# Early modulation weights loaded as rows of both parts, ahead of the first projection weights

### Which function is being tuned?

```python
s_lat = jax.nn.silu(c)
s_ctx = jax.nn.silu(c_ctx)[None]
for l in range(DEPTH):
    mx = jnp.split((s_lat @ w_mod[l] + b_mod[l])[:, None, :], 6, axis=-1)
    mc = jnp.split((s_ctx @ w_mod[l] + b_mod[l])[:, None, :], 6, axis=-1)
    hx = rmsnorm(x, g_mix[l]) * (1 + mx[1]) + mx[0]
    hc = rmsnorm(xc, g_mix[l]) * (1 + mc[1]) + mc[0]
    px = jnp.split(hx @ w_in[l], split_at, axis=-1)     # q, k, v, gate, ... each a group of columns
    pc = jnp.split(hc @ w_in[l], split_at, axis=-1)
    ...   # linear attention, neighbourhood attention with a bias table from na_rpb, convolution
    ...   # output projection, then a mixture of experts with 1024 x 1024 weights
```

### Which lines change?

The two early parts are loaded together: load `n` brings one 8 KB row piece per partition (columns of parts 0 and 1 of one `w_mod` row), 1 MB each, eight loads in a row. TensorE multiplies both parts as each load lands, part 1 into the old accumulator and part 0 into a second one (`psum[3]`), 8 matmuls per load. The q/k weights are issued behind all eight. GpSimd writes the bias table of layer 0 only when the last of the eight has landed. VectorE forms both rows before the first columns are taken, and the splits of the first two weight blocks stand inside the loop over the feature blocks, on ScalarE and VectorE, instead of ahead of it.

```diff
--- before.py
+++ after.py
@@ -350,6 +350,10 @@
             at = 2 + seq.index((ml, part)) % 2
             return [rows[:, at, i * MW:(i + 1) * MW] for i in range(3)] + [at]
 
+        def mod_sum(ml, part):
+
+            return (psum[3] if (ml, part) == MOD_EARLY[1] else macc)[:, 0:MW]
+
         def mod_before(ml, part):
 
             seq = [x for seq in [MOD_EARLY] + [mod_late(l) for l in range(DEPTH)] for x in seq]
@@ -611,23 +615,21 @@
                     (slot[:, 0:2 * D].rearrange("p (k n) -> p k n", k=2),
                      io["w_mod"][l, u * 256:(u + 1) * 256, part * D:(part + 1) * D].rearrange("(p k) n -> p k n", k=2))])
 
-            def early_load(m):
-                part = MOD_EARLY[m][1]
-                for u in range(MU):
-                    sp.dma_start(early_slot(m * MU + u).rearrange("p (k n) -> p k n", k=2),
-                                 io["w_mod"][0, u * 256:(u + 1) * 256, part * D:(part + 1) * D].rearrange("(p k) n -> p k n", k=2)
-                                 ).then_inc(*dma(f"early{m * MU + u}"))
+            def early_load(n):
+                u, k = divmod(n, 2)
+                sp.dma_start(early_slot(n), io["w_mod"][0, u * 256:(u + 1) * 256, 0:2 * D].rearrange("(p k) n -> p k n", k=2)[:, k, :]
+                             ).then_inc(*dma(f"early{n}"))
 
             for s, src in enumerate((io["x"], io["ctx"])):
                 sp.dma_start(xres[:, 2 * s:2 * s + 2, :], src.rearrange("b (t p) d -> p (b t) d", p=P)).then_inc(*dma(f"xin{s}"))
-            early_load(0)
+            for n in range(KD):
+                early_load(n)
             for l in range(DEPTH):
                 w = io["w_in"][l]
                 cols = {"v": C_V, "gate": C_GATE, "nq": C_NQ, "nk": C_NK, "nv": C_NV}
 
                 if l == 0:
                     dense_load(("in", l, "qk"), wide(w[:, C_QK:C_QK + UW]))
-                    early_load(1)
 
                 def last_unit(slot, w=w):
                     return [(slot[:, 0:KD * 256].rearrange("p (k n) -> p k n", k=KD),
@@ -800,6 +802,8 @@
                 for h in range(NH):
                     pool.dma_start(tb[7 * h:7 * h + 7, 48:79], io["na_rpb"][l, h, 4:11, :]).then_inc(*dma("tb", l))
                 pool.wait_ge(*past("tb", l))
+                if l == 0:
+                    pool.wait_ge(*past(f"early{KD - 1}"))
                 pool.dma_start(bass.AP(toep, l * 42 * GRID_W * P, [[GRID_W * P, 42], [P, GRID_W], [1, P]]),
                                tb[:, :].rearrange("p (a n) -> p a n", a=1).to_broadcast([42, GRID_W, P])
                                ).then_inc(*dma("toep", l))
@@ -992,11 +996,13 @@
                     for t in range(NT):
                         did(act.copy(xT0[:, 0:4, t * P:(t + 1) * P],
                                      full("xt", t, 0)[:, :].rearrange("p (k n) -> p k n", k=4)), "w_act", "xt", t, 0)
-                    sub_high(0)
-                    sub_high(1)
                     for kk in range(KD):
                         act.wait_ge(*past("h1col", kk))
                         did(act.copy(hTh[:, kk, :], xT0[:, kk, :]), "ht_hi", l, kk)
+                        if kk == 0:
+                            sub_high(0)
+                        if kk == 3:
+                            sub_high(1)
                 else:
                     sub_high(0)
                     sub_high(1)
@@ -1331,7 +1337,7 @@
                 row, bias_, gain, at = mod_rows(ml, part)
                 dve.wait_ge(*past(f"mbias{at}", ml, part))
                 dve.wait_ge(*past("w_full", "mod", ml, part, u))
-                did(dve.tensor_tensor(row, macc[:, 0:MW], bias_, ALU.add), "w_dve", "modp", ml, part)
+                did(dve.tensor_tensor(row, mod_sum(ml, part), bias_, ALU.add), "w_dve", "modp", ml, part)
                 own()
                 if part in (1, 4):
                     dve.wait_ge(*past(f"mgain{at}", ml, part))
@@ -1355,11 +1361,11 @@
 
             def mod_columns(m):
 
-                for u in range(MU):
-                    mod_out(*MOD_EARLY[m], u)
                 b = full("mcol", m)[:, 0:2 * P].rearrange("p (i g q) -> p i g q", i=2, g=4)
                 did(dve.tensor_copy(mcol[:, m, :, :].rearrange("p (g i) s -> p i g s", g=4), b[:, :, :, 0:2]), "w_dve", "mcol", m)
 
+            for ml, part in MOD_EARLY:
+                mod_out(ml, part, MU - 1)
             mod_columns(0)
             for l in range(DEPTH):
                 def sub_low(n):
@@ -1428,8 +1434,6 @@
                         dve.wait_ge(*past("ht_hi", l, kk))
                         did(dve.tensor_tensor(hTl[:, kk, :], xT0[:, kk, :], hTh[:, kk, :].bitcast(F32), ALU.subtract), "ht_lo", l, kk)
 
-                    sub_low(0)
-                    sub_low(1)
                     mod_columns(1)
                     own()
                     for t in range(NT):
@@ -1441,6 +1445,10 @@
                                 *(("h1col", kk) if s_ else ()))
                         if kk:
                             low(kk - 1)
+                        if kk == 1:
+                            sub_low(0)
+                        if kk == 5:
+                            sub_low(1)
                     low(KD - 1)
                     mark("rows_used", l, "mix", 1)
                 else:
@@ -1862,13 +1870,8 @@
 
             def mod_unit(ml, part, u):
 
-                if (ml, part) in MOD_EARLY:
-                    n = MOD_EARLY.index((ml, part)) * MU + u
-                    pe.wait_ge(*past(f"early{n}"))
-                    w = early_slot(n)
-                else:
-                    pe.wait_ge(*landed("mod", ml, (part, u)))
-                    w = slabs(("mod", ml, (part, u)))
+                pe.wait_ge(*landed("mod", ml, (part, u)))
+                w = slabs(("mod", ml, (part, u)))
                 if u == 0 and mod_before(ml, part):
                     pe.wait_ge(*emptied("modp", *mod_before(ml, part)))
                 for k in range(2):
@@ -1885,9 +1888,16 @@
                         mm = pe.transpose(b[:, kk * P:(kk + 1) * P], hT[:, t * D + (4 * c + kk) * P:t * D + (4 * c + kk + 1) * P], ident)
                     full(mm, "xt", t, c)
 
+            for kk in range(KD):
+                pe.wait_ge(*past(f"early{kk}"))
+                for ml, part in MOD_EARLY:
+                    for g in range(4):
+                        at = part * D + g * MW
+                        mm = pe.matmul(mod_sum(ml, part)[32 * g:32 * g + 32, :], scol[:, kk, :], early_slot(kk)[:, at:at + MW],
+                                       start=kk == 0, stop=kk == KD - 1)
+                    if kk == KD - 1:
+                        full(mm, "mod", ml, part, MU - 1)
             for m, (ml, part) in enumerate(MOD_EARLY):
-                for u in range(MU):
-                    mod_unit(ml, part, u)
                 b = take(pe, "mcol", m)
                 pe.wait_ge(*past("modrow", ml, part))
                 row = mod_rows(ml, part)[0]
```

### What did one profiled run look like?

How to read it: one execution, slowest core, us unless ns; L and a number is a source line. 1 busy time by engine, 2 the same in 40 slices (tenths; PEclk the granted TensorE clock), 3 DMA queues, 4 the chain that set the end, 5 groups by cost and what they waited for, 6 DMA issues and landing times.

```text
span 1955.0 us, 50509 instructions
## 1 busy us (share of the span) xinstructions
PE 1694.5 (87%) x21852; PEld 1088.9 (56%) x21852; DVE 504.9 (26%) x1019; ACT 318.5 (16%) x678; POOL 169.2 (9%) x292
## 2 busy tenths in 40 slices
PE   3999999793999997999995599997499898997983
PEld 2789577342566664566652488574355464554641
DVE  2353666635000000000000744664400000000002
ACT  2232322210000000000000433421010000000001
POOL 4300001000000000000000430000000000000000
PEclk7999899895999999999998699898699999999996
DMA  9732344750299999699999593349189999999994
GB/s 341 161 127 65 98 154 143 269 234 22 87 381 391 391 408 410 257 363 404 381 401 362 161 237 130 120 163 368 41 323 407 407 410 408 408 406 414 404 407 166
DMA packets 122248, 548.96 MB, mean 281 GB/s; under 512 B 18322, under 2 KB 46244, under 8 KB 73028
## 3 DMA queue, kind: packets, MB, share of 16 engines
q1 hardware_dynamic: 91092, 487.87, 63.6%
q0 software_dynamic: 16720, 47.55, 8.8%
q10 hardware_dynamic: 14368, 12.59, 2.1%
HBM read 518.90 MB, written 29.05 MB: 280 GB/s over the span
## 4 chain that ended last, share of the span: by engine, by line
PE 68%; DMA 16%; DVE 8%; SPq 3%; ACT 2%; issue 2%; ACTq 0%; POOL 0%; DVEq 0%; POOLq 0%
PE ps L2211 25%; DMA arena<-in_w_down 13%; PE ps L2226 12%; PE ps L1941 6%; PE ps L2121 4%; PE ps L1933 4%; PE ps L2021 3%; PE ps L1876 2%; PE ps L2191 2%; PE ps L1989 2%; PE ps L2012 1%; DMA arena<-in_w_mod 1%; PE ps L2199 1%; DMA arena<-in_w_gate 1%; SPq L617 1%
## 5 line engine op out<-in xcount | busy, mean ns | idle before, releaser
L2211 PE MATMUL ps<-arena 128*32 128x256 f32 x11264 | 636.5, 383 | 46.4 <-DMA arena<-in_w_gate 25.0
L2211 PEld LDWEIGHTS ps<-arena 128*32 128x32 f32 x11264 | 359.6, 111 | 307.9 <-DMA arena<-in_w_gate 36.1
L2226 PE MATMUL ps<-arena 128*32 128x256 f32 x5632 | 329.7, 384 | 23.2 <-DMA arena<-in_w_down 17.1
L2226 PEld LDWEIGHTS ps<-arena 128*32 128x32 f32 x5632 | 179.3, 111 | 149.8 <-issue 33.1
L1834 DVE TENSOR_TENSOR arena<-arena,ps 128x256 f32<-128x256 f32 x88 | 33.1, 418 | 775.4 <-ACT arena L1153 775.4
L1153 ACT ACTIVATE arena<-ps 128x256 f32<-128x256 f32 x88 | 29.0, 381 | 530.8 <-PE ps L2211 530.8
L1828 DVE COPY arena<-ps 128x512 f32<-128x512 f32 x46 | 31.8, 692 | 238.7 <-PE ps L2191 238.7
L883 POOL COPY idx<-idx 64x1 int32 x44 | 7.8, 177 | 937.7 <-PE ps L2191 937.7
L1165 ACT COPY arena<-ps 128x256 f32<-128x256 f32 x88 | 28.5, 376 | 360.5 <-PE ps L2226 360.5
L2121 PE MATMUL ps<-dring,arena 128*128 128x512 f32 x192 | 84.7, 602 | 2.2 <-ACT arena L1125 2.2
L1371 DVE TENSOR_TENSOR sub_lo<-dring,sub_hi 128x768 fp32r<-128x768 f32 (+2 forms) x49 | 50.5, 1033 | 122.3 <-ACT sub_hi L951 122.2
(11 more groups left out here) (294 smaller groups left out, 1691.3 us busy)
## 6 DMA issues: line engine op xcount, KB each, us to landing
arena<-in_w_gate SPq DMA_DIRECT2D x128, 1024.0 KB, 11.8
arena<-in_w_up SPq DMA_DIRECT2D x128, 1024.0 KB, 13.0
arena<-in_w_down SPq DMA_DIRECT2D x128, 1024.0 KB, 17.0
dring<-in_w_mod SPq DMA_DIRECT2D x40, 1024.0 KB, 5.5
dring<-in_w_in SPq DMA_DIRECT2D x12, 1536.0 KB, 12.1
yd<-arena ACTq DMA_DIRECT2D x176, 64.0 KB, 7.7
arena<-in_w_mod SPq DMA_DIRECT2D x8, 1024.0 KB, 18.7
rows<-modd POOLq DMA_DIRECT2D x16, 512.0 KB, 6.6
```

The costliest lines, as they stand in the source:

```text
L2211: mm = pe.matmul(psum[j][32 * g:32 * g + 32, at:at + QW], xT3[:, kk, 32 * j:32 * j + 32], w[:, c * D + g * QW:c * D + (g + 1) * QW], start ...
L2226: mm = pe.matmul(psum[3 + j][32 * g:32 * g + 32, 0:QW], gT4[:, j, c, 32 * m:32 * m + 32], w[:, c * D + g * QW:c * D + (g + 1) * QW], start ...
```

### How fast was the old version?

| what | us |
|---|---|
| time, median of 3 (range) | 1954.52 (1954.39 to 1955.28) |
| the profiled execution's own time / its span | 1956.84 / 1955.0 |
| TensorE busy, share of the span | 87% |
| bias table: issued, then issue to landing | 24.96, then 16.3 |
| q/k weights: the cast that waited for them starts | 29.12 |
| VectorE's first scale and shift of a feature block | 48.69 |
| VectorE per feature block (scale and shift twice / low part) | 0.65 / 0.60 |
| first matmul of the first projection job | 50.95 |

### What happened to the run time?

The kernel needs nearly the same time, 0.41% less.

The changed kernel takes 1947.93 us (median of 7 executions, 1944.57 to 1951.27) beside 1954.5 us of the kernel before (7 executions, 1952.85 to 1956.93). The ratio is 0.9959 with a 95% interval of 0.9944 to 0.9974, so 5 to 11 us less (the quotient of the two medians alone is 0.9966). The profiled execution took 1944.67 us, its span is 1942.8 us.

What follows compares the result with a forecast made beforehand. Prediction: memory waits bound the kernel until about 60 us, then TensorE work; 9.8 us earlier landing minus 1.9 for subtractions minus about 0.6 for late q/k weights saves 7.3 us, 1954.5 to 1947.2 us, range 1942.5 to 1951.5 us.

Steps and rivals of the forecast that it cites:

- Two things leave the way of the last early load, the q/k weights and the table: Early loads: the 1.57 MB q/k weights and the 1.38 MB bias table go from ahead of the last one.
- The last early load lands near 35.3 us: Early loads: 12.4 MB needed, the missing 4.2 MB at about 380 GB/s, so the last landing comes 9.8 us earlier.
- the sum: The prediction's arithmetic: 12.4 MB until the last early landing; then 9.8 minus 1.9 minus about 0.6, 7.3 us saved.
- Behind it, fewer matmuls against more sums and transposes: even: After the last early load: 8 matmuls replace 16, 1 us less; three sums and four transposes, about 1 us more.
- The q/k weights land near 40 us and then hold the loop: VectorE's column loop: q/k weights land last, near 40 us, split halves ready about 42 us, possibly holding the loop.
- The loop ends near 51 us; 7.3 us saved: VectorE's column loop: started at 39 us or held to 42 us, it ends near 51 instead of 58.35 us.
- the 0.6 us for the late q/k weights: Head of the kernel: about 0.6 us of the gain lost because the q/k weights now land last.
- The 1.9 us for the two subtractions in the loop: VectorE's column loop: about 9.7 us, to which the two subtractions inside it add 1.9 us.
- The shift reaches the end nearly whole, so 1947.2 us: TensorE work from 58.35 us on has hardly a gap, so an earlier start carries through: 1954.5 - 7.3 = 1947.2 us.
- The strongest way to a slower kernel: Table writes hold the q/k weights to about 51 us, loop ends near 61, kernel about 1957 us; chance of slower 0.04.

### Why was the prediction right, and which of its steps missed?

The main cause of the gain is the order of transfers. Before the change, the last of the eight early modulation loads came behind the q/k weights (1.57 MB) and beside the write of the bias table (1.38 MB); it was used at 45.08 us, after the change at 34.08 us. The first projection's 174 matmuls behind the last feature block, from which TensorE goes on with hardly a gap, start at 48.52 us (49.21 us in a second profile of the changed kernel) and not at 58.35 us: 9.1 to 9.8 us earlier. This is called the start below. With the order alone undone, and the 8 KB rows, the two accumulators and the place of the splits kept, they start at 57.67 us, and the time is the old one within noise (ratio 0.9993, 0.9977 to 1.0009).

Point by point:

- *Two things leave the way of the last early load, the q/k weights and the table.* Right, but the table stood in its way only together with the q/k weights. Issued behind the fourth early load again, the q/k weights alone delay the last one by 4.5 us and the start by 3.8 to 4.4 us. With only the table's wait taken away, the last early load was still used at 34.16 us; the write held the q/k weights instead and the start came 6.4 to 7.1 us later. With the q/k weights back as well, the write moved the last early load from 38.57 to 42.54 us. Both together cost 8.5 to 9.2 us of the start, less than the sum.
- *The last early load lands near 35.3 us.* It landed by 34.08 us, 1.2 us sooner. The bytes were right (12.5 MB moved by then, 12.4 in the sum), the rate too low: 353 GB/s until 24.3 us, where the sum took the 338 of before, and 404 GB/s from there to the landing, where it took 380. The same new order with 4 KB pieces and one accumulator had its last unit at 35.13 us and the start at 50.27 us, so by these profiles the layout is worth 1.1 to 1.8 us of the start; with the same 8 KB loads, one more profile had the last one at 34.76 us, so part of this may be scatter.
- *Behind it, fewer matmuls against more sums and transposes: even.* Right at half clock, where the way to the first scale and shift took 3.61 us in the second profile (34.08 to 37.69) as before the change (45.08 to 48.69). In the first profile TensorE was at full clock there (granted clock 1.00, against 0.50 in the second), and it took 2.86 us.
- *The q/k weights land near 40 us and then hold the loop.* This step failed. They landed at 38.27 us, and the loop lost 0.05 us to them in the first profile and nothing in the second. ScalarE rounds the first feature block before it casts these weights, and it came free just then: the cast began 0.58 us behind the start of that rounding in the first profile, 0.53 us in the second, and 0.53 us also with the order undone, where these weights had landed at 27.7 us. What set the start was still the last early load and the loop behind it. There is hardly any slack left, though: held to 45.4 us by the table's write, the same weights moved the start by 6.4 to 7.1 us.
- *The loop ends near 51 us; 7.3 us saved.* The main mechanism was right, the size too small: 48.5 to 49.2 us, and 9.1 to 9.8 us. Three terms of the sum were off: the landing came 11.0 us earlier and not 9.8; the 0.6 us for the late q/k weights was 0.05 us or nothing; and the full clock behind the landing, which the sum did not have, gave 0.75 us in the first profile. The 1.9 us for the two subtractions in the loop was right: from the first scale and shift to the start it took 11.5 to 11.6 us, against 9.7 before. So 11.0 minus 1.9 is the 9.1 us of the second profile, and 0.75 more is the 9.8 us of the first.
- *The shift reaches the end nearly whole, so 1947.2 us.* The median was 1947.93 us, but that it comes so near is in part luck. The head gained 1.8 to 2.5 us more than predicted, and the difference of the medians, 6.6 us, is 2.5 to 3.2 us less than the head gained (the ratio, 0.9959, would be 8.0 us). No new wait shows behind the head: from the start to the first long stretch of the output projection it is 321.3 us before and 321.2 us after. What differs behind it follows the granted clock: the spans of the two profiled executions are 12.2 us apart, 2.4 us more than the head gained, and the last expert's 128 matmuls took 10.06 us at a clock of 0.52 before and 7.11 us at 1.00 after. The whole times scatter as much: the kernel before, unchanged, had medians of 1954.5, 1958.13 and 1958.12 us in three sets of executions, and a second set of the changed kernel gave 1947.06 against 1958.12 us, 11.1 us less. The gain of the head lies within the interval of either set (ratio 0.9959, 0.9944 to 0.9974; and 0.9935, 0.9906 to 0.9964). That the missing 2.5 to 3.2 us are scatter is therefore likely, but the stage in which they arose is not shown.
- *The strongest way to a slower kernel: the table's small pieces start just when the q/k weights come in and hold them to about 51 us.* It did not happen, but it was the right danger. When the table's write was issued at 29.1 us, with only its wait taken away, it held the q/k weights to 45.4 us and the start to 55.63 us. That one execution took 1958.99 us, which includes 1901.5 us behind the start, where two profiles of the changed kernel have 1894.3 and 1891.6 us. What saves the changed kernel is that the write is issued at 34.71 us, less than 4 us before these weights land: no packet of it moved by 38.3 us.
- Not in the sum at all: where the splits of the first weight blocks stand. With them put back ahead of the loop the start came 2.2 to 2.9 us later, since the casts and subtractions then wait for the late weights with everything behind them. With the order of transfers undone it is the other way round: the q/k weights come early, and the subtractions in the loop only add their 1.9 us.

### What carries over to other kernels?

Where a stage waits for transfers, write down what the last of its loads stands behind and beside, on every queue, and move out what is needed later; here this gave 9 us, with the same bytes loaded. What a store on another queue costs depends on what it runs beside: the write of the 1.38 MB table cost 6.4 to 7.1 us when it ran beside the q/k weights at the end of the queue, more than its bytes, and 4.0 us of the landing when it ran beside the early loads. A wait that ends the chain can be a near tie: look at whether its engine was idle before it. And when a load is made late on purpose, look at what stands behind its first use in the order of each engine, and judge by the start of the next stage in the trace when the whole time scatters by more than the gain.

### What did the runs show of the hardware?

- The same program scattered more than its first executions suggest: the first three of the kernel before lay within 0.9 us, 16 others between 1950.57 and 1961.91 us, and 8 executions of the changed kernel between 1934.35 and 1951.15 us. The two shortest (1934.35 and 1934.53 us) had a mean granted clock of 0.940, the longest (1951.15 us) 0.931; what lowers the clock in one execution and not in another was not found.
- The loads ran at 413 GB/s (24 to 30 us, the kernel after). The Trainium skill, "HBM Reference", section "Specifications (TRN2)", says that a core that streams alone gets about 425 GB/s and each of two about 358 GB/s; the number agrees with the first, on this run of one core.
- The issue of loads could block SyncE for long. Eight 1 MB loads in a row took it 5.90 us in 8 KB rows (2.81 to 8.71 us) and 14.52 us in 4 KB pieces. Four of them issued behind the q/k weights took 15.01 us in 4 KB pieces and 15.11 and 15.54 us in 8 KB rows, so there the long rows did not help. That did not set the landings, as the engines were full meanwhile (DMA share 0.92 to 0.93 until 24.3 us and 1.01 to 1.06 from there to 30 us).
- GpSimd's table write took no share of the 16 engines for some us after it was issued: issued at 34.71 us, with 0.11 MB on its queue by 40 us, it landed 16.2 us after its issue, as long as the 16.3 us before.
